# Second tile's tokens ahead of the first four dot products, and the gate row stored by ScalarE's queue

## The diff under test

On VectorE, the second tile's scaling (now in four pieces), last addition, gate row and tokens stand ahead of the first four dot products, not behind them. The scaling waits for one more unit of the last output block to be used (`last_used`, counted one further). The gate row is stored by ScalarE's queue, ahead of the second tile's token copies, not by GpSimd's queue behind the tenth `u` gather. On TensorE the first tile's transposes and queries come after five of the sixteen steps of output block `NP`, not eight.

```diff
--- before.py
+++ after.py
@@ -1741,7 +1741,7 @@
                     sp.dma_start(held[slot - RING], units[u][0]).then_inc(held_in[slot - RING][0], 16)
             sp.wait_ge(q_full, NCH + 1)
             sp.dma_start(gf[0:1], t["g_final"].rearrange("(a n) -> a n", a=1)).then_inc(last_rows_in, 16)
-            sp.wait_ge(mods_out, 128)
+            sp.wait_ge(x_in2, 48)
             sp.dma_start(gate2[0:1], mods_dram[0:1, 5 * D:6 * D]).then_inc(last_rows_in, 16)
             sp.wait_ge(fin_done, 1)
             sp.dma_start(t["out"][0, 0:P, :], h[:, 0]).then_inc(out_sem, 16)
@@ -1767,12 +1767,6 @@
             pool.iota(iota16[:], pattern=[[1, K]], base=0, channel_multiplier=0,
                       allow_small_or_imprecise_dtypes=True).then_inc(iota_ready, 1)
 
-            def store_gate2():
-
-                pool.wait_ge(mod_free, NG8 + 4)
-                pool.dma_start(mods_dram[0, 5 * D:6 * D].rearrange("(j n) -> j n", j=4), mod_rows[0:P:32])\
-                    .then_inc(mods_out, 16)
-
             def gather(m, table, row, landed):
 
                 i, j = divmod(m, K)
@@ -1791,10 +1785,9 @@
                 elif m == NV + 3:
                     pool.wait_ge(h_ready, len(parts))
                 elif m == NV + 4:
-                    pool.wait_ge(hr_done, NP + 1)
+                    pool.wait_ge(hr_done, 2 * NP)
                 elif m == NV + 5:
                     pool.wait_ge(f_ready, 8)
-                    store_gate2()
                 else:
                     pool.wait_ge(u_used, m - NU + 1)
                 gather(m, t["peer_u"][0], u_buffer(m), u_landed(m)[0])
@@ -1927,7 +1920,7 @@
                     if m % K == (COPY_AT if i else FIRST_COPY_AT) and EARLY_HEADS + i < HEADS:
                         score_copy(EARLY_HEADS + i)
                     if m == 0:
-                        act.wait_ge(mods_out, 128)
+                        act.wait_ge(x_in2, 48)
                     if m >= NDIAG:
                         act.wait_ge(v_used, m - NDIAG + 1)
                     act.activation(diag[:, m % NDIAG], ident[:], ACT.Copy, scale=wgt[:, i % 2, m % K:m % K + 1])\
@@ -1943,6 +1936,9 @@
             for e in range(NP, len(parts)):
                 squares(e)
             root(1)
+            act.wait_ge(mod_free, NG8 + 4)
+            act.dma_start(mods_dram[0, 5 * D:6 * D].rearrange("(j n) -> j n", j=4), mod_rows[0:P:32])\
+                .then_inc(x_in2, 16)
             token_copies(1)
             for g in range(NG):
                 i, lo = divmod(groups[g][0], K)
@@ -1987,10 +1983,10 @@
                 cols = slice(p * OUT_COLS, (p + 1) * OUT_COLS)
                 v.tensor_tensor(f[:, 0, cols], h[:, 0, cols], scale2[:, cols], ALU.mult).then_inc(hr_done, 1)
 
-            def scaled_second():
-
-                v.wait_ge(h_ready, len(parts))
-                v.tensor_tensor(f[:, 1], h[:, 1], scale2, ALU.mult).then_inc(hr_done, 1)
+            def scaled_second(p):
+
+                cols = slice(p * OUT_COLS, (p + 1) * OUT_COLS)
+                v.tensor_tensor(f[:, 1, cols], h[:, 1, cols], scale2[:, cols], ALU.mult).then_inc(hr_done, 1)
 
             def mixed_rows(e):
 
@@ -2019,7 +2015,7 @@
                 step(v.tensor_reduce(rss[:, i:i + 1], ssq[:, i], AX.X, ALU.add))
                 step(v.tensor_scalar(rss[:, 2 + i:3 + i], rss[:, i:i + 1], 1.0 / D, EPS, ALU.mult, ALU.add))
                 v.reciprocal(rss[:, 2 + i:3 + i], rss[:, 2 + i:3 + i]).then_inc(rinv, 1)
-                v.wait_ge(hr_done, NP + i)
+                v.wait_ge(hr_done, NP * (i + 1))
                 v.wait_ge(rstd2, i + 1)
                 if i == 0:
                     v.wait_ge(vec_in[2], 16)
@@ -2173,7 +2169,7 @@
 
                 for c in range(4):
                     cols = slice(c * 512, (c + 1) * 512)
-                    v.wait_ge(last_used, NV + c + 1)
+                    v.wait_ge(last_used, NV + c + 2)
                     step(v.tensor_tensor(ps[:, 4 + c, :], ps[:, 4 + c, :], gate2[:, cols], ALU.mult))
                     v.tensor_tensor(h[:, 1, cols], h[:, 1, cols], ps[:, 4 + c, :], ALU.add).then_inc(y_used, 1)
 
@@ -2197,13 +2193,16 @@
             mixed_rows(NP)
             select_second_half()
             gate2_vector(KD - 1)
-            dots(range(0, 4))
+            v.wait_ge(last_used, NV + 1)
+            for p in (*range(NBOTH), NP - 1):
+                scaled_second(p)
             mixed_rows(NP + 1)
-            scaled_second()
-            tokens(1)
+            scaled_second(NBOTH)
             v.wait_ge(late_sum, 3)
             v.wait_ge(mods_out, 112)
             v.tensor_tensor(mod_rows, ps[:, 7, :], mod_rows, ALU.add).then_inc(mod_free, 1)
+            tokens(1)
+            dots(range(0, 4))
             picking = iter(())
             for g in range(NG):
                 i, lo = divmod(groups[g][0], K)
@@ -2271,7 +2270,7 @@
                     if k % QK == QK - 1 and k < KD - 1:
                         if e < NBOTH:
                             last.then_inc(unit_done, 1)
-                        elif e == NP or (e == NP + 1 and k < 2 * QK):
+                        elif e >= NP:
                             last.then_inc(last_used, 1)
                 if ks.stop == KD:
                     last.then_inc(out_full, 1)
@@ -2371,12 +2370,12 @@
                 last = pe.transpose(ps[:, 6, s * P:(s + 1) * P], skn[:, s], ident[:])
             last.then_inc(sk_tr, 1)
             out_block(NP - 1)
-            out_block(NP, range(0, UK))
+            out_block(NP, range(0, 5))
             transposes(0)
             first_query(0)
-            out_block(NP, range(UK, UK + 2))
+            out_block(NP, range(5, 7))
             first_scores(0)
-            out_block(NP, range(UK + 2, KD))
+            out_block(NP, range(7, KD))
             out_block(NP + 1)
             pe.wait_ge(late_used, 3 * KD)
             for j in range(4):
```

## What the kernel has to compute

```python
h_lat = h_lat + mod_l[2] * mix_lat                    # mix_lat = m @ w_out
f_lat = modulate(rmsnorm(h_lat, g_norm2[layer]), mod_l[3], mod_l[4])
h_lat = h_lat + mod_l[5] * peer_ffn(f_lat, ...)       # mod_l[5]: "gate2"
return rmsnorm(h_lat, g_final)

def block(xb):                                        # peer_ffn, 128 tokens at a time
    q = (xb @ w_query).reshape(128, 8, 2, 128)
    s = einsum('thsc,snc->thsn', q, sk)
    sv, si = lax.top_k(s, 16)
    ...                                               # 16 best sums of pairs: e_idx, softmax g
    u = expert_u[e_idx]; v = expert_v[e_idx]          # rows of 2048 floats
    act = gelu(einsum('td,thkd->thk', xb, u))
    return einsum('thk,thkd->td', g * act, v)
```

## The kernel as it stood

| what | value |
|---|---|
| median time of three runs | 2281.69 us |
| profiled execution: own time, span | 2281.66 us, 2279.8 us |
| busy: PE, DVE, ACT, POOL | 88%, 60%, 21%, 46% |
| HBM read, mean rate | 772.12 MB, 343 GB/s with writes |
| DMA rate in the 40 slices from about 1030 us on | 414 to 422 GB/s, but for the last slice |
| chain that ended last | PE 45%, DMA 35%, POOL 11% |
| its largest line | the `v` gathers' DMA, 33% |
| DVE, dot products (nT and mT buffers) | 167 and 84, 2292 ns each |

### One profiled run, no edit

How to read it: one execution, slowest core, us unless ns; L and a number is a source line. 1 busy time by engine, 2 the same in 40 slices (tenths; PEclk the granted TensorE clock), 3 DMA queues, 4 the chain that set the end, 5 groups by cost and what they waited for, 6 DMA issues and landing times.

```text
span 2279.8 us, 21374 instructions
## 1 busy us (share of the span) xinstructions
PE 1996.7 (88%) x7866; PEld 1111.6 (49%) x7866; DVE 1368.4 (60%) x2137; ACT 472.5 (21%) x1019; POOL 1056.0 (46%) x929
## 2 busy tenths in 40 slices
PE   6999999999999999798997998878877777777777
PEld 4443348888888864464553554423322222222222
DVE  5644864788873535866555556556656665665644
ACT  3117740344331000211110110111111011111011
POOL 0012323898991100345544555655555555555542
PEclk9999999999999999899999999999999999999999
DMA  9977885445558989899999999999999999999996
GB/s 343 337 228 209 298 314 176 136 145 148 147 147 297 377 320 364 340 380 416 421 420 414 422 418 421 421 422 421 422 421 422 421 422 421 422 422 422 421 421 276
DMA packets 241404, 787.22 MB, mean 345 GB/s; under 512 B 25578, under 2 KB 146610, under 8 KB 166162
## 3 DMA queue, kind: packets, MB, share of 16 engines
q0 software_dynamic: 83792, 574.96, 61.8%
q1 hardware_dynamic: 145828, 201.45, 26.4%
q10 hardware_dynamic: 11680, 9.44, 1.3%
HBM read 772.12 MB, written 9.47 MB: 343 GB/s over the span
## 4 chain that ended last, share of the span: by engine, by line
PE 45%; DMA 35%; POOL 11%; issue 3%; DVE 3%; SPq 2%; ACT 1%; ACTq 0%; DVEq 0%; POOLq 0%
DMA vb<-in_peer_v,eidx 33%; PE ps L2410 14%; PE ps L1363 9%; PE ps L2332 4%; PE ps L1574 4%; PE ps L1333 3%; PE ps L2269 2%; PE ps L1348 2%; PE ps L1603 1%; POOL vb L1779 1%; DMA w_ring<-in_w_ada 1%; PE ps L1308 1%; SPq L262 1%; POOL big L618 1%; POOL big L590 1%
## 5 line engine op out<-in xcount | busy, mean ns | idle before, releaser
L2410 PE MATMUL ps<-vb,diag 128*128 128x512 f32 x2032 | 935.7, 608 | 232.8 <-DMA vb<-in_peer_v,eidx 230.6
L2410 PEld LDWEIGHTS ps<-vb,diag 128*128 128x128 f32 x2032 | 375.9, 192 | 781.0 <-issue 401.2
L1779 POOL DMA_INDIRECT vb<-in_peer_v,eidx x256 | 405.7, 1585 | 517.5 <-PE ps L2410 501.8
L2192 DVE CUSTOM_DVE_ANT_0 nT<-nT,f 128x2048 f32<-128x2048 f32 x167 | 382.1, 2292 | 314.2 <-DMA nT<-in_peer_u,eidx 313.8
L1363 PE MATMUL ps<-nT,w_ring 128*128 128x256 f32 (+1 forms) x1472 | 381.6, 418 | 0.0
L1363 PEld LDWEIGHTS ps<-nT,w_ring 128*128 128x128 f32 x1472 | 276.8, 190 | 95.0 <-issue 65.8
L2192 DVE CUSTOM_DVE_ANT_0 mT<-mT,f 128x2048 f32<-128x2048 f32 x84 | 192.2, 2292 | 163.4 <-DMA mT<-in_peer_u,eidx 163.2
L1779 POOL DMA_INDIRECT nT<-in_peer_u,eidx x167 | 183.7, 1100 | 66.9 <-issue 50.3
L1953 ACT ACTIVATE gel<-hd 128x2 f32<-128x2 f32 (+1 forms) x130 | 26.2, 202 | 900.2 <-DVE hd L2192 900.2
L1779 POOL DMA_INDIRECT mT<-in_peer_u,eidx x84 | 97.2, 1157 | 31.9 <-issue 25.0
L1933 ACT ACTIVATE diag<-ident,wgt 128x128 f32<-128x128 f32 x256 | 90.9, 394 | 83.8 <-PE ps L2410 73.8
(11 more groups left out here) (418 smaller groups left out, 2155.6 us busy)
## 6 DMA issues: line engine op xcount, KB each, us to landing
w_ring<-in_w_ada SPq DMA_DIRECT2D x80, 1024.0 KB, 8.6
w_ring<-in_w_in SPq DMA_DIRECT2D x50, 1024.0 KB, 7.7
w_ring<-in_w_ada POOLq DMA_DIRECT2D x16, 1024.0 KB, 6.1
w_ring<-in_peer_w_query SPq DMA_DIRECT2D x16, 1024.0 KB, 23.1
w_ring<-in_w_proj_b SPq DMA_DIRECT2D x8, 1024.0 KB, 7.7
w_ring<-in_w_proj_a SPq DMA_DIRECT2D x8, 1024.0 KB, 8.4
w_ring<-in_w_out SPq DMA_DIRECT2D x8, 1024.0 KB, 6.3
vb<-in_w_out SPq DMA_DIRECT2D x5, 1024.0 KB, 14.4
```

The lines of the kernel that those rows point to most:

```text
L1779: pool.indirect_dma_start(row, None, table, bass.IndirectOffsetOnAxis(ap=eidx[:, i % 3, j:j + 1], axis=0))\
L2192: v.tensor_tensor_reduce(u_buffer(m), u_buffer(m), f[:, i // HEADS], 1.0, 0.0, ALU.mult, ALU.add, hd[:, i % 2, m % K:m % K + 1]).then_inc( ...
L2410: last = pe.matmul(ps[:, 4 * tile + c, :], diag[:, m % NDIAG], vb[m % NV][:, c * 512:(c + 1) * 512], start=(r == 0), stop=(r == HEADS * K ...
```

## A guess before measuring

The prediction took DMA traffic to bound the kernel. Its terms, -1.3 (earlier start), -3.0 (hole at 995 us) and +0.8 (wait for the first dot product), summed to -3.5 us, or 2278.2 us, range 2273.5 to 2282.5.

## Timing with the edit

The kernel now needs 0.51% more time.

| | median, us | five runs each | ratio to before (95% interval) |
|---|---|---|---|
| before | 2281.69 | 2279.8 to 2282.25 | |
| after | 2292.47 | 2290.36 to 2293.35 | 1.0051 (1.0040 to 1.0063) |

The changed kernel is slower by 10.8 us. The profiled execution has a span of 2290.7 us, against 2279.8 before: 10.9 us.

What follows compares the result with a forecast made beforehand.

Steps and rivals of the forecast that it cites:

- the earlier start: First DMA hole, 935 to 940 us: three matmuls fewer ahead of the first tile's transposes bring the first gather forward, 1.3 us gained.
- the hole at 995 us: DMA at 995 to 1005 us, gather queue idle for the second head's selection: selection some 5 us earlier, 3 us back.
- the wait for the first dot product: First gather of value rows waits for a dot product ending near 961.3, not 952.6 us; queued transfers limit the cost to 0.8 us.
- The end moves by DMA time gained or lost ahead of 1060 us: From 1060 us on DMA is full at 420 GB/s, so the end moves by earlier DMA gains or losses and little else.
- The strongest slower case: DMA runs dry at once while the gather queue waits: the full 8.7 us lost, less 1.3, giving 2289 us.

## Review

### Why the prediction was wrong

The forecast was 3.5 us faster, 2278.2 us, with a range of 2273.5 to 2282.5; the kernel became 10.8 us slower. The main cause: with the tokens early, SyncE's queue asked for the weights of the third query product (the queries of the third head) at 989 us instead of 999 us, into a DMA filled with gathers. The second load then took 36.1 us to land instead of 9.4, TensorE stood 29.4 us, the `v` buffers were not freed, GpSimd's queue stood 28.8 us, and at 1030 to 1040 us the DMA moved 111 GB/s instead of 412. With the gathers held back until the weights had landed, and nothing else altered, the load took 15.6 us and the kernel 2281.9 us; with the loads put into the gathers' own queue it took 2281.83. Either gives back 10.6 us by the medians (10.7 and 9.6 by the ratios to the kernel before). The DMA's dry stretch at 960 us was a second loss, and the two aren't independent: with three more `u` sets gathered ahead of the first `v` sets that stretch was filled, the weight wait of the profiled run fell to 16.4 us as well, and the median was 2278.0 us, with three of ten runs at 2286 us or more.

In the prediction's own terms, estimated from the DMA's rates: the earlier start gained 2.5 us where 1.3 was forecast, the hole at 995 us gave back 3.2 where 3.0 was (4.8 from 975 to 1010 us), the wait for the first dot product cost 7.7 where 0.8 was, and the hole behind the weight wait cost 11.2 us, which the sum put at nothing.

Step by step:

- *The end moves by DMA time gained or lost ahead of 1060 us.* Right: from there on the rate is 420 GB/s before and 421 after, and the DMA's holes account for the difference (11.6 us by their rates, 10.9 in the spans).
- *Three matmuls fewer bring the first gather 1.3 us earlier.* The way was right, the size was not: the 16 matmul rows of 7.03 us in the profile before are eight steps of the output product, two rows each (in the changed kernel five steps are 10 rows of 4.45 us). Three steps are 2.6 us. The first transposes came 3.2 us earlier (921.39 to 918.22 us), of which 0.8 us were there ahead of the change: the block before them was added to the residual at 914.00 instead of 914.79 us. The first window of the DMA gained about 2.5 us.
- *The selection moves up and fills the hole at 995 us, 3 us back.* This happened: the gathers went on at 998.33 us, not 1002.16, and the rates there were 409 and 393 GB/s instead of 252 and 284. The selection ended 3.8 us earlier (999.06 to 995.22 us) where 5 were forecast; the gather's wait itself ended with a dot product that stands right behind the selection on VectorE. But **this is the step that failed**, because it stopped there. The hole was just the time in which the weight loads had the DMA nearly to themselves: from 999 to 1010.6 us they had 72.7% of the engines' time against 17.4% for the gathers. Asked for into a full queue, they had 22.7% from 989 to 1027 us. The prediction followed the gathers and never asked what else passed through that hole, though it had TensorE's query path moving up by 8 us.
- *The DMA queue runs dry for 0.8 us while the gathers wait for the first dot product.* Mis-sized: the DMA moved 33 GB/s from 960 to 965 us, and the loss around it was 7.7 us. With the weight loads in the gathers' queue, gathering three more `u` sets first, which fills this stretch, was worth 5.5 us (2281.83 to 2276.3 us). Of the 3.4 MB thought to be still queued at 955 us the DMA moved 1.9 MB by 960 us (378 GB/s for 5 us), and little more by 965.
- *The strongest slower case, 2289 us by a dry DMA.* It had the sign and nearly the size, in part by luck. The dry stretch was real, at 7.7 us where 8.7 were named, but the gains of 7.3 us would about have paid for it: in the kernel with the loads in the gathers' queue that stretch was still dry, at 63 GB/s, and the time, 2281.83 us, was within the noise that of the kernel before. What made the change slower was the weight wait, which this case didn't name.

The Trainium skill, page "DMA: Bandwidth & Descriptors", section "Queues, rings and completion order", says that each DMA engine takes turns between the queues it has work for, a packet at a time. The trace agrees in kind: while the loads were under way in the changed kernel, from 989 to 1027 us, the queue of the loads moved 2512 packets of about 1.2 KB and that of the gathers 1721 of about 7.2 KB, so that the queue of small pieces got the smaller part of the bytes. The turns weren't one for one in the profile's packets: from 989 to 998 us there were 252 of the loads against 475 of the gathers.

What stays open: with the three `u` sets gathered first and the loads left in SyncE's queue, ten runs spread from 2274.64 to 2291.91 us. The one that was profiled had a weight wait of 16.4 us; that the long runs had a wait like the 29.4 us is likely, and not shown.

### What to carry to other kernels

When the DMA is the limit, an idle stretch in it isn't only a loss: look at what small, urgent transfer lands in it before filling it. Follow each engine that the change makes earlier to the transfer it asks for next, and read what the DMA queues hold at that new moment; asking earlier can mean landing later. Where an urgent load competes with a deep queue of bulk gathers, either place it in that queue by order or hold the bulk back for it; both gave back about 10 us here.

### What was not expected of the hardware

- In the changed kernel the loads on SyncE's queue, beside a full gather queue, had 8.3% of the DMA engines' time at first (989 to 998 us; the gathers had 92.4%).
- Issuing a load can stall its own queue: in the changed kernel the load issued at 991.5 us, behind the two of the third query product, took 20.7 us to issue, where 0.37 us is usual, and the next one was issued at 1012.3 us. With the gathers held back until those two had landed, the longest took 8.6 us.
